# Output products two input products behind in the second FFN of a two-layer encoder, with two moved weight splits and one more filler

### Which function is being tuned?

```python
def swiglu(x, w_in, w_out):
    gate, up = jnp.split(x @ w_in, 2, axis=-1)
    return (jax.nn.silu(gate) * up) @ w_out

for layer in range(DEPTH):                       # DEPTH = 2, D_MODEL = 1024, D_FF = 2816
    mix = hgrn2_mixer(h, ...) if layer < N_A else swa_sink_mixer(h, ...)
    h = layer_norm(ALPHA * h + mix, ln_gain[layer, 0], ln_bias[layer, 0])
    h = layer_norm(ALPHA * h + swiglu(h, w_ffn_in[layer], w_ffn_out[layer]),
                   ln_gain[layer, 1], ln_bias[layer, 1])
    ...
return h[:, N_META:]
```

### What was edited?

In the second FFN the output product of a step follows the input product two steps later, so that two are left for the end, and the order of the weight units follows. The last turn stands before the last two outputs. In its first steps the turn moves from behind the second input unit to behind the third. In the norms in front of the two FFNs one VectorE low-part split each is taken later. Three filler matmuls stand before the turns of the third attention batch; the two before the fourth stay.

```diff
-BATCH_WARM = [2, 2, 2]
+BATCH_WARM = [2, 2, 3, 2]
+LAG = [1, 2]
...
             panel(("in", layer, j, t), [("in", layer, j, k) for k in range(4)])
-            if s > 0:
-                jo, to = steps[s - 1]
+            if s >= LAG[layer]:
+                jo, to = steps[s - LAG[layer]]
                 panel(("out", layer, jo, to), [("out", layer, jo, k) for k in range(2)])
         if layer == 1:
-            panel(("out", layer, *steps[-1]), [("out", layer, FG - 1, k) for k in range(2)])
+            for jo, to in steps[-LAG[1]:]:
+                panel(("out", layer, jo, to), [("out", layer, jo, k) for k in range(2)])
             return
...
                 nc.vector.bn_stats(st[:, 6 * q:6 * q + 6], r).then_inc(c, 1)
-                if q == 1:
-                    between()
...
-                product(pe, ("in", layer, j, t), XH[t], XL[t], n, bank[s % 2][0:n, :], between={2: lambda: middle(s)})
-                if s > 0:
+                product(pe, ("in", layer, j, t), XH[t], XL[t], n, bank[s % 2][0:n, :], between={3 if layer == 1 and s < 3 else 2: lambda: middle(s)})
+                if s >= LAG[layer]:
 
                     between = None
-                    if layer == 1 and s == len(steps) - 1:
-                        between = lambda: turn(s)
                     if layer == 0 and s == 1:
 
                         between = lambda: norm_tensor(pe, norm, 1, ACC[1])
-                    out(s - 1, between)
+                    out(s - LAG[layer], between)
             last = len(steps) - 1
             if layer == 1:
+                turn(last)
+                out(last - 1)
                 out(last)
                 return
...
-                        fine_stats(dve, lambda: split_lo(dve, ("ob", 0, 1)))
+                        fine_stats(dve)
                         fine_rows(dve)
+                        split_lo(dve, ("ob", 0, 1))
...
                             split_lo(dve, ("oa", 1, 1, 0))
-                            split_lo(dve, ("rows", 0))
-                        norm_split_vector(dve, norm, t, ACC[t])
+                        norm_split_vector(dve, norm, t, ACC[t], (lambda: split_lo(dve, ("rows", 0))) if t == 0 else None)
...
             values(0)
             values(1)
+            keep_clock(ident, const[:, 0:WARM_W], bank[0], BATCH_WARM[2])
             turn(2)
 
             pe.wait_ge(a_lg, BATCHES)
             out_turn(0)
-            keep_clock(ident, const[:, 0:WARM_W], bank[5], BATCH_WARM[2])
+            keep_clock(ident, const[:, 0:WARM_W], bank[5], BATCH_WARM[3])
             turn(3)
```

More of the change, by code:

```diff
@@ L1417, in quarter, with fine_stats @@
             return slice(256 * q, 256 * (q + 1))
-        def fine_stats(dve, between):
+        def fine_stats(dve):
             c, st, (b0, b1) = n_chain[2][0], stat[:, 0, :], OB
```

### Where does the old version spend its time?

The page is one execution under the profiler, slowest core; times in us unless marked ns, Lnnn a source line. Parts: engine busy times, 40 slices in busy tenths (PEclk is TensorE's granted clock), DMA queues, the critical chain, the costliest instruction groups (busy, mean ns, idle before and its releaser), DMA issues.

```text
span 683.9 us, 11056 instructions; the slowest of 8 cores (680.0 to 683.9 us)
## 1 busy us (share of the span) xinstructions
PE 662.1 (97%) x3506; PEld 551.3 (81%) x3506; DVE 470.7 (69%) x651; ACT 354.7 (52%) x512; POOL 87.1 (13%) x60
## 2 busy tenths in 40 slices
PE   8999999999999999999999999999999998999995
PEld 6988878889988878887677988889977797788773
DVE  4852567777452678775986687777677557998874
ACT  4542566546232655645444455554346573867760
POOL 0016600000126500001000000000004660000000
PEclk9999999999999999999999999999999999999998
DMA  7853299747302512247559698966732778899960
GB/s 236 271 208 131 93 247 100 186 123 225 116 31 93 165 53 77 80 152 251 165 160 290 193 262 255 330 209 198 218 115 93 246 236 291 251 301 353 313 224 31
DMA packets 43864, 129.50 MB, mean 189 GB/s; under 512 B 8848, under 2 KB 13520, under 8 KB 43808
## 3 DMA queue, kind: packets, MB, share of 16 engines
q1 hardware_dynamic: 41504, 124.57, 57.2%
q10 hardware_dynamic: 2304, 4.22, 4.2%
HBM read 124.44 MB, written 4.33 MB: 188 GB/s over the span
## 4 chain that ended last, share of the span: by engine, by line
PE 74%; DVE 7%; ACT 5%; SPq 4%; issue 4%; DMA 4%; DVEq 0%; ACTq 0%; POOL 0%; POOLq 0%
PE bank L661 11%; PE bank L663 11%; PE bank L662 11%; PE bank L1580 9%; PE bank L746 5%; SPq L597 4%; PE bank L1581 4%; PE bank L1683 3%; PE bank L1684 3%; PE bank L1685 3%; DMA out_raw<-in_weights 3%; PE bank L747 2%; DVE WL L632 2%; PE bank L894 2%; PE bank L781 2%
## 5 line engine op out<-in xcount | busy, mean ns | idle before, releaser
L632 DVE TENSOR_TENSOR WL<-raw,WH 128x1024 fp32r<-128x1024 f32 x151 | 185.9, 1270 | 46.0 <-ACT WH L623 45.5
L623 ACT ACTIVATE WH<-raw 128x1024 fp32r<-128x1024 f32 x160 | 161.1, 1052 | 31.1 <-DMA raw<-in_weights 22.7
L661 PE MATMUL bank<-WH,XRH 128*128 128x512 f32 x224 | 89.8, 401 | 0.0
L662 PE MATMUL bank<-WL,XRH 128*128 128x512 f32 x224 | 88.4, 395 | 0.0
L663 PE MATMUL bank<-WH,XRL 128*128 128x512 f32 x224 | 88.4, 395 | 0.0
L1580 PE MATMUL bank<-XB,WH 128*128 128x416 f32 x288 | 87.1, 367 | 0.0
L632 DVE TENSOR_TENSOR XRL<-raw,XRH 128x1024 fp32r<-128x1024 f32 x28 | 39.1, 1402 | 57.1 <-ACT XRH L623 57.1
L661 PE MATMUL bank<-WH,XB 128*128 128x512 f32 (+1 forms) x184 | 74.1, 403 | 2.6 <-DVE XB L1550 2.0
L1581 PE MATMUL bank<-XB,WL 128*128 128x208 f32 x288 | 74.1, 257 | 0.0
L663 PE MATMUL bank<-WH,XB 128*128 128x512 f32 (+1 forms) x184 | 72.5, 394 | 0.0
L662 PE MATMUL bank<-WL,XB 128*128 128x512 f32 (+1 forms) x184 | 72.4, 393 | 0.0
(11 more groups left out here) (229 smaller groups left out, 1143.0 us busy)
## 6 DMA issues: line engine op xcount, KB each, us to landing
raw<-in_weights SPq DMA_DIRECT2D x160, 512.0 KB, 8.2
raw<-in_hist SPq DMA_DIRECT2D x28, 512.0 KB, 5.9
bias_raw<-in_weights SPq DMA_DIRECT2D x14, 512.0 KB, 17.3
out_raw<-in_weights SPq DMA_DIRECT2D x8, 512.0 KB, 16.0
bias_scratch<-AO ACTq DMA_DIRECT2D x1, 3712.0 KB, 44.1
R<-in_weights SPq DMA_DIRECT2D x5, 512.0 KB, 12.4
side_raw<-in_weights SPq DMA_DIRECT2D x5, 512.0 KB, 14.0
gainB<-in_ln_gain SPq DMA_DIRECT2D x4, 512.0 KB, 6.4
```

The lines of the kernel that those rows point to most:

```text
L623: nc.scalar.activation(hi, raw_of(u), ACT.Copy).then_inc(hi_done, 1)
L632: nc.vector.tensor_tensor(lo, raw_of(u), hi.bitcast(F32), ALU.subtract)\
L661: nc.tensor.matmul(to, sh, wh, start=one, stop=False)
L662: nc.tensor.matmul(to, sh, wl, start=False, stop=False)
```

### How long did it take before?

| | us |
|---|---|
| median of three runs (lowest to highest) | 685.83 (684.8 to 692.28) |
| profiled execution: its own time | 685.46 |
| its span on the slowest core, core 5 | 683.9 |
| spans of the eight cores | 680.0 to 683.9 |
| PE busy, share of the span | 662.1, 97% |
| DVE busy | 470.7, 69% |
| ACT busy | 354.7, 52% |
| one WL split on DVE, mean (L632, x151) | 1.27 |
| one WH split on ACT, mean (L623, x160) | 1.05 |
| HBM read over the span | 124.44 MB |

### What was predicted before the run?

The prediction took TensorE as busy nearly all the time in the second FFN, so only waits and slow-clock time could go. Savings of 0.6 + 0.9 + 0.6 = 2.1 us gave 683.7 us, range 680.7 to 687.0.

### Faster or slower?

Run time went up by 0.69%.

| | before | after |
|---|---|---|
| median of 22 executions each (us) | 686.97 | 692.94 |
| lowest (us) | 684.8 | 685.9 |
| executions over 691 us | 6 of 22 | 20 of 22 |
| profiled execution: its own time; its span (us) | 685.46; 683.9 | 692.82; 691.3 |
| spans of the cores in it (us) | 680.0 to 683.9 | 680.1 to 691.3 |

The changed kernel is slower: ratio 1.0069, 95% interval 1.0045 to 1.0094. The ratio leaves out executions in a second, slower state, in which one die runs over 1% longer than the other or the time is over 1.5% above the fastest; the medians include them, so the quotient of the medians, 1.0087, lies above the ratio.

A forecast was written before the change was run, and what follows sets the result against it.

The forecast's parts named there:

- the terms of the sum: Second FFN's waits 0.6 us, first FFN's earlier start 0.9 us, third batch's clock 0.6 us: together 2.1 us saved.
- Its strongest way to the slower side: Second FFN: early HB waits of 2 to 3 us never recovered as the weight stream slips, and filler misses: 688 us.
- Most waits for HWL turn into waits for HB: Second FFN: 2.9 us of waits for the hidden tile's low part go, mostly becoming HB waits; about 0.6 us left.
- The moved split of the first FFN's norm: Norm before the first FFN: first product starts up to 1.0 us earlier, nothing behind takes it back: 0.9 us saved.
- the saving of the second norm: Norm before the second FFN: shorter by up to 0.7 us, which the same stream of weights swallows.
- The filler: Third batch: three matmuls of some 0.2 us fill the 0.59 us gap; 1.4 us saved if the clock stays up.
- Even odds: Third batch: equal chances of 1.4 us saved, if the clock stays up, or 0.1 us added; counted as 0.6 us.

### Why was the prediction wrong?

**The outcome and its main cause.** Forecast were 683.7 us (680.7 to 687.0) and a chance of 0.93 for within 1%; the median came out at 692.94 us against 686.97 us before, ratio 1.0069 [1.0045, 1.0094]. The main cause is TensorE's clock in the second FFN, and what brings it down is the part of the change with the outputs two input products behind. On pairs of neighbouring cores the granted clock falls to 0.81 near 583 us, a state between 1.2 and 2.4 GHz, for the rest of this FFN; below, such a pair is called held. Matmul starts are then 0.26 us apart instead of 0.23 us, and this FFN took 107.3 us on two held cores, and 108.6 us on one that also fell to 0.50 for some 3 us, instead of 98.5 us on a core at full clock. One held pair is enough, as the slowest core is the time; 19 of the 22 executions had one. The parts were then run apart on one chip, where the kernel before had no held pair in 31 executions. With the outputs put back to one product behind, and the filler and moved splits kept, no execution of 10 had such a pair, and the ratio was 0.9992 [0.9979, 1.0005]. With the outputs two behind alone, 7 of 10 had one, and it was 1.0087 [1.0058, 1.0116]; with the moved splits beside them, 4 of 10, and with the filler alone, 1 of 10.

The clock is not all that was missed. The two executions of the changed kernel under 691 us took 685.9 and 686.45 us, while the 16 of the kernel before under 691 us have a median of 686.5 us. So at full clock, too, little of the forecast gain of 2.1 us is there; the terms of the sum follow below.

**The step that failed.** The prediction treated the clock as a matter of the third attention batch and counted 0.23 us for every matmul of the second FFN. It had no term and no rival in which that FFN's own clock falls. Its strongest way to the slower side, 688 us, was longer waits for HB. The kernel before gave a hint in its times: its median of three was 685.83 us and its highest 692.28 us, in the range where the executions with held pairs lie; 6 of its 22 executions lie there.

The Trainium skill, in "TensorE: Matmul & The Clock Gate", Part 1 on the clock gate, describes a third state beside the two: a peak-current limit that takes "the whole die to K/N = 13/16" once three of its cores run dense matmuls. The level agrees with the rows: 13/16 is 0.8125, and they show 0.81. Its reach does not: here pairs of cores were held while the other cores of their die stood at 1.00, and that with all eight cores on dense work, at 1.00 until 583 us; the measurement decides. That the limit reacts to current no run here shows.

**Most waits for HWL turn into waits for HB: right in kind, too small in size.** Forecast was that VectorE, bound to its weight splits, makes TensorE wait some 2 us for HB early on, and that 0.6 us is left as a gain. The premise held: on core 1 the early HB product came at 591.69 us, against 591.88 us before, and VectorE was busy without a gap from 583 to 600 us. On this core, at full clock, the waits of TensorE for HWL went from 1.6 us to none and those for HB from 0.7 to 4.0 us, 3.0 us of it in one piece near 590 us. So the balance there was a loss of 1.7 us in waits where a gain of 0.6 us was counted. Part of the error was core 5, on which the sum rested: it had 2.9 us of HWL waits, and with those for HB it went from 3.6 to 3.9 us, while cores 1, 3, 4 and 6 had only 0.7 to 1.6 us of HWL waits to give. The long wait has a second cost: on core 0 the clock then fell to 0.50 for about 3.4 us, an estimate from its mean of 0.83 from 590 to 600 us; cores 4 and 5 fell likewise. Where this part ran alone, cores at full clock came out at 684.5 us against 683.0 us before.

**The moved split of the first FFN's norm: the saving came, and most of it was taken back.** The idle 1.02 us before its first product vanished. The forecast was that "nothing behind it takes this back". With both moved splits and the filler, but the outputs one behind, the second FFN started 1.4 us earlier than with the filler alone (574.4 against 575.8 us, medians of cores) and the final norm began at 675.1 against 675.0 us. TensorE's waits for HWL and HB in that FFN grew instead, on one core from 3.9 to 6.0 us, and the DMA engines, which bring the weights, were at a mean share of 0.99 from 600 to 650 us there (1.00 with the filler alone). Over ten executions of each, cores at full clock have a median span of 682.9 us against 683.3 us, so some 0.4 us was kept. The two moved splits were not run apart. The forecast had said that the weight stream of the second FFN would swallow the saving of the second norm, and should have said the same of everything ahead of it.

**The filler: the clock as hoped, the price mis-sized.** Even odds were given for the clock to stay up; with the filler alone it stood at 1.00 on all eight cores where five had dipped. But a filler matmul is two instructions in the trace, and three took 1.36 us up to the turn, not 0.6 us. From the first FFN's first product to the turns took 211.5 us with the filler against 210.95 us before, both on core 1, so some 0.5 us was paid, and cores that dipped before took 1.1 to 1.2 us more from these turns to the fourth batch's than any did with the filler. Alone it measured 1.0015 [0.9992, 1.0037]: no gain.

**What stays open.** Whether the later turn or the new order of products and weight units brings the 0.81 on was not settled. The runs meant for it fell on a chip where the kernel before is held too (692.95 us), and there the change costs nothing: 1.0001 [0.9984, 1.0018]. With the outputs two behind, an earlier turn cost more there: 1.0047 [1.003, 1.0064] and 1.0079 [1.0053, 1.0104], with a wait for HB of 3.7 us instead of 2.2 us on one core. The filler and the splits may raise the odds of a held pair: 19 of 22 executions had one with all three parts, but beside these, 6 of 22 executions of the kernel before were over 691 us, and beside the parts none of 31 had a held pair, so the counts cannot be set side by side.

### What carries over to other kernels?

When all cores run dense matmuls, look at the granted clock and span of every core in many executions before counting a change of one per cent: here one order of the same work had no held pair in 10 executions, and another, on the same chip, had one in 7 of 10. Before a wait is counted as gained, ask what sets the next thing that the engine needs; here VectorE's fixed splits did, so the wait only changed its name. And where the last stage is paced by its weights, most of the time saved ahead of it does not reach the end: here some 0.4 of 1.4 us did.

### What did the runs show of the hardware that was not expected?

- A granted clock of 0.81, with matmul starts 0.26 us apart, that comes on at nearly the same time on both cores of a pair (583.0 and 583.2 us on cores 3 and 2; 583.6 and 583.8 us on cores 7 and 6, each from the start of its own span).
- Chips differ in it: the same kernel before took 687.29 us with no held pair in 31 executions on one chip, and 692.95 us with every execution held on another.
- A stall of 2.9 to 3.0 us on TensorE was followed by half clock on some cores at full clock and not on others of the same execution: cores 0, 4 and 5 fell to 0.50, core 1 stayed at 1.00. Of the held cores, with a stall of 2.0 to 2.2 us, 6 and 7 fell to 0.50, and 2 and 3 stayed at 0.81.
